# Routed experts on one core: the first group's down products are placed ahead of three packed gathers, and routing weights are spread by transposes

**Profile.** How to read it: one execution, slowest core, us unless ns; L and a number is a source line. 1 busy time by engine, 2 the same in 40 slices (tenths; PEclk the granted TensorE clock), 3 DMA queues, 4 the chain that set the end, 5 groups by cost and what they waited for, 6 DMA issues and landing times.

```text
span 2128.6 us, 31381 instructions
## 1 busy us (share of the span) xinstructions
PE 1711.6 (80%) x13201; PEld 1058.3 (50%) x13201; DVE 437.6 (21%) x1085; ACT 407.7 (19%) x961; POOL 0.6 (0%) x5
## 2 busy tenths in 40 slices
PE   6999997899999877999996575556899975765656
PEld 5868664567576544586762131211577541322213
DVE  3343210124633101135300010000253200100002
ACT  3041311123523111224121010000233210000001
POOL 0000000000000000000000000000000000000000
PEclk9999999999999999999998787887999998777878
DMA  9878799987636999934699999999926799999996
GB/s 358 273 271 333 291 415 418 370 246 259 215 139 279 391 405 417 318 127 139 227 409 419 421 421 421 421 422 421 364 90 259 281 418 421 421 421 421 421 422 272
DMA packets 186899, 716.14 MB, mean 336 GB/s; under 512 B 28636, under 2 KB 96136, under 8 KB 117896
## 3 DMA queue, kind: packets, MB, share of 16 engines
q1 hardware_dynamic: 186044, 713.61, 85.4%
q10 hardware_dynamic: 716, 0.53, 0.1%
HBM read 826.30 MB, written 1.05 MB: 389 GB/s over the span
## 4 chain that ended last, share of the span: by engine, by line
PE 52%; DMA 36%; DVE 5%; SPq 3%; ACT 2%; issue 2%; ACTq 0%; DVEq 0%
DMA ring<-in_w 27%; PE ps L1043 20%; PE ps L1518 7%; PE ps L1421 6%; DMA ring<-in_moe_w_up 6%; PE ps L1569 2%; PE ps L1020 2%; PE ps L1449 2%; PE ps L1431 2%; PE ps L1188 1%; PE ps L1404 1%; SPq L849 1%; DMA ring<-in_ada_w 1%; DMA ring<-in_moe_w_gate 1%; SPq L915 1%
## 5 line engine op out<-in xcount | busy, mean ns | idle before, releaser
L1518 PE MATMUL ps<-ring,ptb 128*32 128x512 f32 x1904 | 305.6, 796 | 192.7 <-DMA ring<-in_w 180.3
L1518 PEld LDWEIGHTS ps<-ring,ptb 128*32 128x32 f32 x1904 | 79.8, 140 | 404.8 <-issue 390.5
L1421 PE MATMUL ps<-ring,hT 128*32 128x256 f32 x3072 | 192.0, 408 | 50.8 <-DMA ring<-in_moe_w_up 29.2
L1569 PE MATMUL ps<-ring,pb 128*32 128x512 f32 x1024 | 149.2, 733 | 72.5 <-DMA ring<-in_w 71.2
L1421 PEld LDWEIGHTS ps<-ring,hT 128*32 128x32 f32 x3072 | 115.4, 117 | 133.7 <-issue 84.0
L1043 PE MATMUL ps<-xT,ring 128*128 128x256 f32 (+2 forms) x640 | 140.0, 388 | 1.4 <-ACT xT L1871 0.6
L1043 PEld LDWEIGHTS ps<-xT,ring 128*128 128x128 f32 (+2 forms) x640 | 115.0, 187 | 27.2 <-issue 9.0
L1569 PEld LDWEIGHTS ps<-ring,pb 128*32 128x32 f32 x1024 | 40.1, 130 | 173.0 <-issue 168.6
L1043 PE MATMUL ps<-hT,ring 128*128 128x256 f32 x544 | 121.1, 385 | 1.5 <-ACT hT L1871 1.5
L2705 DVE TENSOR_TENSOR kT<-pb,ps 128x1024 f32<-128x1024 f32 x8 | 9.8, 1221 | 512.0 <-ACT pb L2084 512.0
L1043 PEld LDWEIGHTS ps<-hT,ring 128*128 128x128 f32 x544 | 104.7, 194 | 17.0 <-issue 1.9
(11 more groups left out here) (507 smaller groups left out, 1878.0 us busy)
## 6 DMA issues: line engine op xcount, KB each, us to landing
ring<-in_w SPq DMA_DIRECT2D x358, 1024.0 KB
ring<-in_moe_w_gate SPq DMA_DIRECT2D x96, 1024.0 KB
ring<-in_moe_w_up SPq DMA_DIRECT2D x96, 1024.0 KB
ring<-in_moe_w_down SPq DMA_DIRECT2D x96, 1024.0 KB
ring<-in_ada_w SPq DMA_DIRECT2D x48, 1024.0 KB
ring<-in_diff_w_in SPq DMA_DIRECT2D x12, 1024.0 KB
ring<-in_w_o SPq DMA_DIRECT2D x8, 1024.0 KB
ring<-in_ple_gate_w SPq DMA_DIRECT2D x8, 1024.0 KB
```

Of the source, the lines that this page charges most:

```text
L1421: last = mmul(ps[32 * j:32 * j + 32, a, 0:ff], xblk[g % 2][:, k, 32 * j:32 * j + 32], w[j][:, ff * k:ff * k + ff], start=(k == 0), stop=(k ...
L1518: last = mmul(ps[32 * j:32 * j + 32, 2 * a + h, :], xg[:, k, 32 * j:32 * j + 32], w[j][2 * k2 + h], start=(k == 0), stop=(k == C - 1))
L1569: last = mmul(ps[32 * j:32 * j + 32, 6 + h, :], hidT2[:, c, 32 * j:32 * j + 32], w[j][2 * c2 + h], start=(c == 0), stop=(c == C - 1))
```

**Starting point.**

- median of 3 runs: 2131.33 us (2130.61 to 2134.07)
- the profiled execution: 2130.7 us, span 2128.6 us
- TensorE busy: 1711.6 us (80%)
- VectorE, ScalarE busy: 437.6 us (21%), 407.7 us (19%)
- load queue q1: 713.61 MB, 85.4% of 16 engines' span
- chain that ended last: PE 52%, DMA 36%, DVE 5%

**Reference program.**

```python
def hier_moe(h, w_grp, b_grp, w_exp, b_exp, w_gate, w_up, w_down):
    ...
    wts = jax.nn.softmax(val, axis=-1) * p_top
    eid = grp * MOE_EXPERTS_PER_GROUP + idx
    combine = jnp.sum(jax.nn.one_hot(eid, MOE_EXPERTS, dtype=jnp.float32) * wts[..., None], axis=1)
    y = jnp.zeros_like(t)
    for gi in range(MOE_GROUPS):
        sl = slice(gi * MOE_EXPERTS_PER_GROUP, (gi + 1) * MOE_EXPERTS_PER_GROUP)
        a = jax.nn.silu(jnp.einsum('td,edh->teh', t, w_gate[sl])) * jnp.einsum('td,edh->teh', t, w_up[sl])
        a = a * combine[:, sl, None].astype(a.dtype)
        y = y + jnp.einsum('teh,ehd->td', a, w_down[sl]).astype(t.dtype)
    return y.reshape(B, S, D)
```

**Change tried.** In each of the two routed layers, the call of `down` for group 0 moves from behind the last three `gather_half` calls to right behind `hidden_T`; for later groups the order stays. The 8 products that spread the routing weights over the partitions become 8 transposes.

```diff
                         for a in range(4):
                             for tt in range(TT):
                                 o0 = T * (a % 2) + P * tt
-                                last = mmul(ps[:, 2 + a // 2, o0:o0 + P], Lw[:, a, tt:tt + 1].to_broadcast([P, P]), ident,
-                                            start=True, stop=True)
+                                last = tr(ps[:, 2 + a // 2, o0:o0 + P], Lw[:, a, tt:tt + 1].to_broadcast([P, P]))
                         last.then_inc(S("lr_mm"), 1)
                         pe.wait_ge(S("e1_D"), E1_DISPATCHES * m + 2)
                         gather_half(0, 0, 4)
                     if g:
                         scatter(g - 1)
                     hidden_T(g)
+                    down(g)
                     if g == 0:
                         gather_half(0, 1, 0)
                         pe.wait_ge(S("e1_D"), E1_DISPATCHES * m + 3)
...
                         gather_half(1, 0, 2)
                         pe.wait_ge(S("e1_xg_ready"), x0 + 3)
                         gather_half(1, 1, 4)
-                    down(g)
                 scatter(E1_GROUPS - 1)
```

**Outcome.** Change in run time: +0.4%.

The change makes the kernel slightly slower: 2137.16 us median of 20 runs against 2129.14 us before (20 runs), ratio 1.004, 95% interval 1.0027 to 1.0053. The profiled execution of the changed kernel took 2141.27 us, its span is 2139.2 us.

The account below looks back on a forecast made before the run. The weight stream was taken to bound the kernel where the change acts; its hole is moved, not closed, +0.5 us in each routed layer, twice about +1 us, which gives 2132.3 us, from 2128.5 to 2137.

Parts of the forecast that it names:

- The down weights come earlier, and the weight stream has no hole at 238: Routed layer, group 1: down weights issued at about 234, not 243.99; stream runs on from 238 to about 246.
- Group 1's gate products start 3.2 us later: Routed layer: down products and their wait add 4.16 us, transposes save 0.94 us; start at 248.8 instead of 245.62.
- Their first half takes 7.11/2: Group 1's gate products: after this half, group 2's gate weights are issued at about 252.5 instead of 250.22.
- The hole is moved, not closed: +0.5 us: Weight stream, each routed layer: group 2's gate weights move from about 253.5, before from about 253.
- the forecast's 246: Weight stream, first routed layer: estimated end of group 1's down weights, three megabytes at 393 GB/s from about 238.
- The strongest way to a slower end: Both routed layers: group 1's later start passes on whole, 3.2 us in each, 2137.8 us; slower had chance 0.14.

**Why the prediction was wrong.**

The prediction was no measurable change, +1 us on the 2131.3 us of the first three runs: 2132.3 us within 2128.5 to 2137.0. The measured ratio is 1.004 (1.0027 to 1.0053), 2137.16 us against 2129.14, +8.0 us: slower.

The main cause is the move of group 0's down products ahead of the three gathers; the move alone, without the transposes, measured 1.0069 (1.0046 to 1.0091), and the transposes alone 1.0001 (0.9981 to 1.0020). Over 140 runs the change as a whole takes 9.5 us (7.7 to 11.3) in two layers. It loses time in two ways that one experiment parts: with ten products of constants put into the new wait, so that TensorE's clock stays up, 3.9 us of it (2.3 to 5.6) came back, and 5.5 us (4.1 to 7.0) stayed.

Point by point:

- *The down weights come earlier, and the weight stream has no hole at 238.* Right. They are issued at 232.37 instead of 243.99 and the stream runs on until about 244.4.
- *Group 1's gate products start 3.2 us later (4.16 for the down products and the wait ahead of them, less 0.94 for the transposes).* Right: they begin 31.74 us after group 0's (248.13 - 216.39), 28.36 before (245.62 - 217.26), so 3.4 us later. Eight transposes took 1.09 us where the sixteen product records took 2.05.
- *Their first half takes 7.11/2, so the gate weights of group 2 are issued at 252.5.* This step failed first. The sum moved the products and left their speed as it was, but it had not asked what TensorE does in the place that they leave. The down products had stood in the time in which ScalarE evacuates and copies the blocks. Without them TensorE stands still for 5.22 us, not 1.65, its granted clock falls to 0.50 (1.2 GHz), and the gate and up products of group 1 take 9.86 us. The gate weights of group 2 are issued 38.47 us after group 0's gate products began, not the 35.2 of the forecast; with the wait filled by ten products of constants, 35.72 at a clock of 1.00, and the 3.9 us of both layers came back. The Trainium skill, "TensorE: Matmul & The Clock Gate", Part 1, says that the array's clock goes to half after the engine has been idle; the trace agrees, with 0.50 after 5.22 us of standing still and 1.00 after 1.65.
- *"The hole is moved, not closed: +0.5 us" in each layer.* Too small even at the full clock. With the wait filled the stream is behind by 1.1 us in the first and 1.0 us in the second layer at 45 us after group 0's gate products (dry, that is without traffic, for 13.7 and 13.4 us instead of 12.6 and 12.4). Both ends of the hole were off. It begins 0.8 us earlier than the forecast's 246, at 245.2 on the clock of the trace before (244.4 + 0.87): the forecast moved three megabytes at 393 GB/s, and the two windows before the stream ran dry show 430 and 418. And the gate weights are issued 0.5 us later than forecast (35.72 less 35.2). In the second layer the stream is then dry for 1.4 us more than before at 45 to 60 us. The forecast took the stream to be full behind the hole, so that only the hole counts.
- *The strongest way to a slower end: the late start passes on whole, 3.2 us in each layer, 2137.8 us.* That the measured 2137.16 us lies so near is luck: the forecast stood on 2131.3 us where 20 runs gave 2129.14, and what came is the sum of the clock, which this rival did not have, and of a part that stayed with the clock up.

Open: that the 5.5 us that stayed are the price of the late start is argued and not shown, since no run keeps the move and starts group 1 at its old time. Half of it, 2.8 us in each layer, would be most of the 3.4 us, but the lengths of the two layers show 3.3 us in the first and 0.7 us in the second, 4.0 in sum, and the dry time of the stream 3.3 us (33.2 in the mean, less 29.9). These are set against a single trace of the kernel before, whose execution took 2130.7 us where the mean of 96 is 2128.5; and traces of one kernel scatter too, the two lengths of the changed kernel from 475.1 to 480.6 us. So where the rest lies was not found.

**What to carry to other kernels.**

Before products are moved forward to free a buffer early, look at the wait that they filled where they stood: the row of the next products names it, and the move lengthens that wait by what it takes out. If the wait becomes long enough that the clock falls, the products behind it are paid at the lower clock; here ten products of constants in the wait kept the clock up and gave back 3.9 of 9.5 us. And a sum that counts only the hole in a busy stream can be too small where the engine that frees its slots starts late: with the clock up, a start 3.4 us later in each of two layers still went with a loss of 5.5 us, where the holes were forecast to grow by 1 us.

**What the runs showed of the hardware.**

A float32 product of 128 columns shows as two records and a transpose of a 128x128 float32 tile as one: eight products, sixteen records, took 2.05 us, eight transposes, eight records, 1.09 us. The granted clock fell to 0.50 in or right behind each of the eight waits of 5.0 to 5.2 us that the changed kernel (three traces) and the move alone (one) show before the gate products of group 1, and it was 1.00 after those of 1.4 to 1.65 us in the kernel before and with the transposes alone. What a fall cost varied: the gate and up products of group 1, 7.11 us at 1.00, took from 8.56 to 9.86 us behind the same wait.
